# The flipped projection pairs of a mixing layer as merged 512-column matmuls over four PSUM banks

## What was changed

All nine pairs of a layer go through `merged` in four banks. Its first 256 columns of a bank hold the high-by-high and low-by-high passes, the other 256 the high-by-low pass. At the eviction ScalarE copies the second halves of two banks to SBUF (`crossing`) and VectorE adds them to the first halves (`summed`, `pair_sum`, `xq_sum`); each pair is evicted in two such halves, after features 0, 1 and after features 2, 3. The query pair uses banks 0 to 3, the key pair 4 to 7, the five pairs after them all banks 0 to 3, the cross-attention queries 0 to 3 and 4 to 7. Scalings that were part of an eviction become instructions of their own. `merged` gets waits ahead of single features (`free`), and the orders of ScalarE and VectorE are changed to suit.

```diff
-            def merged(r3, c, part, b, tiles=None, half_sem=None, fourth_free=None):
+            def merged(r3, c, part, b, tiles=None, half_sem=None, fourth_free=None, free=()):
@@ in some(ks, fs):
                     for f in fs:
                         if f == 3 and fourth_free is not None:
                             fourth_free()
+                        if part == 0 and f in free:
+                            free[f]()
                         for k in ks:
@@ TensorE, mixing
-                flipped(L3, m0, 0, A, tiles=tl)
-                flipped(L3, m0 + 1, 1, A, tiles=tl)
-                inv_turn(in_layer(l, ST_MIX), T_MIX, 6)
-                flipped(L3, m0 + 2, 0, B)
-                flipped(L3, m0 + 3, 1, B)
+                merged(L3, m0, 0, 0, tl)
+                merged(L3, m0 + 1, 1, 0, tl)
+                inv_turn(in_layer(l, ST_MIX), T_MIX, 7)
+                merged(L3, m0 + 2, 0, 4, fourth_free=lambda: pe.wait_ge(inv_ready, l * 3 + 5))
+                merged(L3, m0 + 3, 1, 4)
+                wait_dve("qT")
...
-                wide(L3, m0 + 5, 0, A)
-                wide(L3, m0 + 6, 1, A)
-
-                wait_dve("kT")
-                flipped(L3, m0 + 7, 0, B)
-                flipped(L3, m0 + 8, 1, B)
+                wide(L3, m0 + 5, 0, B)
+                wide(L3, m0 + 6, 1, B)
+                def summed(n):
+                    return {0: lambda: wait_dve(f"sum{n}a"), 2: lambda: wait_dve(f"sum{n}b")}
+                merged(L3, m0 + 7, 0, 0, free={0: lambda: wait_dve("f_hi"), 2: lambda: wait_act("v")})
+                merged(L3, m0 + 8, 1, 0, half_sem=pair_half)
                 wait_dve("cT")
                 scores(0, True).then_inc(l_pe.sem, l_pe.one("S0"))
 
-                wait_act("v")
-                flipped(L3, m0 + 9, 0, A)
+                merged(L3, m0 + 9, 0, 0, free=summed(0))
                 wait_dve("pn0")
                 prob_turn(0).then_inc(l_pe.sem, l_pe.one("PT0"))
-                flipped(L3, m0 + 10, 1, A)
+                merged(L3, m0 + 10, 1, 0, half_sem=pair_half)
                 wait_dve("PT0")
                 values(0).then_inc(l_pe.sem, l_pe.one("PV0"))
                 scores(1, True).then_inc(l_pe.sem, l_pe.one("S1"))
...
-                wait_act("zb")
-                flipped(L3, m0 + 15, 0, B)
+                merged(L3, m0 + 15, 0, 0, free=summed(3))
                 wait_dve("pn3")
                 prob_turn(3).then_inc(l_pe.sem, l_pe.one("PT3"))
-                flipped(L3, m0 + 16, 1, B)
+                merged(L3, m0 + 16, 1, 0, half_sem=pair_half)
                 wait_dve("PT3")
                 values(3).then_inc(l_pe.sem, l_pe.one("PV3"))
 
-                wait_dve("KT0")
+                wait_dve("sum4a")
                 wide(L3, m0 + 17, 0, A)
                 wide(L3, m0 + 18, 1, A)
-                wait_dve("KT1")
+                wait_dve("sum4b")
                 wide(L3, m0 + 19, 0, B)
@@ TensorE, cross-attention queries
-                flipped(L3, m0 + 27, 0, B)
+                merged(L3, m0 + 27, 0, 4)
                 l_pe.one("XQ2")
-                flipped(L3, m0 + 28, 1, B, half_sem=l_pe.sem)
+                merged(L3, m0 + 28, 1, 4, half_sem=l_pe.sem)
@@ ScalarE
+                def pair_cross(n):
+                    act.wait_ge(pair_half, 5 * l + n + 1)
+                    if n:
+                        wait_dve(f"sum{n - 1}a")
+                    did(crossing(0, q_tok[:, 0, :]), f"cross{n}a")
+                    used(L3, m0 + 8 + 2 * n)
+                    if n:
+                        wait_dve(f"sum{n - 1}b")
+                    did(crossing(2, q_tok[:, 1, :]), f"cross{n}b")
@@ VectorE
+                def pair_sum(n, dst):
+                    for half in range(2):
+                        wait_act(f"cross{n}{'ab'[half]}")
+                        did(nc.vector.tensor_tensor(dst[half], main_of(2 * half), tiles2(q_tok[:, half, :]), add),
+                            f"sum{n}{'ab'[half]}")
...
-                did(nc.vector.tensor_tensor(kTx[:, 0:4, :], two_banks(0), over(inv_mem, 4), mul), "KT0")
+                pair_sum(3, (kTx[:, 0:2, :], kTx[:, 2:4, :]))
                 wait_pe("S3")
                 did(masked(3), "soft3")
                 wait_act("exp3")
@@
                 did(values_rest(2, colsL[:, L_ATT:L_ATT + 4]), "oT_lo2")
+                wait_own("sum3b")
+                did(nc.vector.tensor_tensor(kTx[:, 0:4, :], kTx[:, 0:4, :], over(inv_mem, 4), mul), "KT0")
                 unit(17)
@@
                 did(nc.vector.tensor_tensor(accT[:, :, :], accT[:, :, :], zbT, mul), "y")
                 unit(18)
+                pair_sum(4, (kTx[:, 4:6, :], kTx[:, 6:8, :]))
+                wait_own("sum4b")
+                did(nc.vector.tensor_tensor(kTx[:, 4:8, :], kTx[:, 4:8, :], over(inv_mem, 4), mul), "KT1")
...
```

More of the change, by code:

```diff
@@ L79 @@
         "XQ2", "SX0", "SX1", "SX2", "PX0", "SX3", "PX1", "PX2", "PX3"]
-L_ACT = ["fexp", "fln", "v", "cT_hi", "zc", "exp0", "oT_hi0", "osq0", "exp1", "oT_hi1", "osq1", "exp2", "zb", "oT_hi2", "osq2", "exp3",
-         "yc_hi", "ysq", "oT_hi3", "osq3", "k_hi", "V1", "v_hi", "xq_hi0", "xq_hi1", "xq_hi2",
+L_ACT = ["q_cross", "k_cross", "fexp", "fln", "v", "cT_hi", "cross0a", "cross0b", "exp0", "cross1a", "cross1b", "oT_hi0", "osq0",
+         "exp1", "cross2a", "cross2b", "oT_hi1", "osq1", "exp2", "cross3a", "cross3b", "oT_hi2", "osq2", "exp3",
+         "cross4a", "cross4b", "oT_hi3", "osq3", "yc_hi", "ysq", "k_hi", "V1", "v_hi", "xq_cross0", "xq_cross1", "xq_hi0", "xq_hi1", "xq_cross2", "xq_hi2",
+         "xq_cross3", "xq_hi3",
          "xexp0", "xexp1", "PX0", "xexp2", "PX1", "xexp3", "PX2", "PX3"]
[L83 to L87, removed]
+L_DVE = ["inv_sq", "q_sum", "qT", "bcol", "k_sum", "kT", "f_lo", "f_hi", "f", "fabs", "logf", "cum", "cT", "sum0a", "sum0b", "pad", "soft0", "rinv0", "pn0", "PT0",
[5 rows of a table added]
          "xr3", "xn3", "PX2", "PX3"]
@@ L179, in program @@
         qT, kT = qkT[:, 0], qkT[:, 1]
+        xq = qkT[:, :, :, :].rearrange("p a k n -> p (a k) n")
         zcT = cu[:, 0].rearrange("p t n -> p (t n)").rearrange("p (c n) -> p c n", c=4)
@@ L247, in program @@
         inv_T, inv_ready = sem("inv_T"), sem("inv_ready")
+        pair_half = sem("pair_half")
         alibi_ready = sem("alibi_ready")
@@ L575, in merged @@
                         last = some(range(4), fs)
-                        if fs[0] == 0:
+                        if fs[0] == 0 and half_sem is not None:
                             last.then_inc(half_sem, 1)
@@ L841, in _ @@
                     fw = w_hi[:, slot(m0 + 4), k * F_STEP:k * F_STEP + P]
-                    mm(ps[:, 4, 0:S], fw, xT_hi[:, k, :], k == 0, False)
-                    last = mm(ps[:, 4, 0:S], fw, xT_lo[:, k, :], False, k == KT - 1)
+                    mm(ps[:, 0, 0:S], fw, xT_hi[:, k, :], k == 0, False)
+                    last = mm(ps[:, 0, 0:S], fw, xT_lo[:, k, :], False, k == KT - 1)
                 last.then_inc(unit_used, 1)
-                wait_dve("qT")
-                wide(L3, m0 + 5, 0, A)
-                wide(L3, m0 + 6, 1, A)
-                wait_dve("kT")
-                flipped(L3, m0 + 7, 0, B)
-                flipped(L3, m0 + 8, 1, B)
+                wide(L3, m0 + 5, 0, B)
[4 more added lines that the diff above has]
+                merged(L3, m0 + 8, 1, 0, half_sem=pair_half)
                 wait_dve("cT")
                 scores(0, True).then_inc(l_pe.sem, l_pe.one("S0"))
-                wait_act("v")
-                flipped(L3, m0 + 9, 0, A)
+                merged(L3, m0 + 9, 0, 0, free=summed(0))
                 wait_dve("pn0")
                 prob_turn(0).then_inc(l_pe.sem, l_pe.one("PT0"))
-                flipped(L3, m0 + 10, 1, A)
+                merged(L3, m0 + 10, 1, 0, half_sem=pair_half)
                 wait_dve("PT0")
@@ L862, in _ @@
                 scores(1, True).then_inc(l_pe.sem, l_pe.one("S1"))
-                wait_act("zc")
-                flipped(L3, m0 + 11, 0, B)
+                merged(L3, m0 + 11, 0, 0, free=summed(1))
                 wait_dve("pn1")
                 prob_turn(1).then_inc(l_pe.sem, l_pe.one("PT1"))
-                flipped(L3, m0 + 12, 1, B)
+                merged(L3, m0 + 12, 1, 0, half_sem=pair_half)
                 wait_dve("PT1")
@@ L873, in _ @@
                 tl = turns_before(l, 2)
-                wait_dve("u")
-                flipped(L3, m0 + 13, 0, A, tiles=tl)
+                wait_dve("sum2b")
+                merged(L3, m0 + 13, 0, 0, tl)
                 wait_dve("pn2")
                 prob_turn(2).then_inc(l_pe.sem, l_pe.one("PT2"))
-                flipped(L3, m0 + 14, 1, A, tiles=tl)
+                merged(L3, m0 + 14, 1, 0, tl, half_sem=pair_half)
                 wait_dve("PT2")
@@ L916, in _ @@
                 tl = turns_before(l, 3)
-                flipped(L3, m0 + 25, 0, A, tiles=tl)
-                flipped(L3, m0 + 26, 1, A, tiles=tl)
-                flipped(L3, m0 + 27, 0, B)
```

(138 more changed lines are left out.)

## The computation

```python
def second_block(x, mem, ...):
    for l in range(DEPTH_2):                                  # 2 layers
        x = x + 0.5 * swiglu(rmsnorm_2(x, g_ffn1[l]), w_ffn1_gu[l], w_ffn1_down[l])

        h = rmsnorm_2(x, g_mix[l])
        z = h @ w_mix_in[l]
        zb, zc, zv, zq, zk, zval, zf = jnp.split(z, SPLITS, axis=-1)   # 512 columns each, zf 8
        y_conv = zb * causal_depthwise_conv(zc * zv, w_conv[l])
        log_f = jax.nn.log_sigmoid((zf + b_f[l]).astype(jnp.float32))
        ...
        y_att = forgetting_attention(q, k, v, log_f)
        y = jnp.concatenate([rmsnorm_2(y_conv, g_conv_out[l]),
                             rmsnorm_2(y_att, g_att_out[l])], axis=-1)
        x = x + y @ w_mix_out[l]
        x = x + memory_cross_attention(rmsnorm_2(x, g_xattn[l]), rmsnorm_2(mem, g_mem[l]),
                                       w_xq[l], w_xkv[l], w_xo[l])
        x = x + 0.5 * swiglu(rmsnorm_2(x, g_ffn2[l]), w_ffn2_gu[l], w_ffn2_down[l])
    return rmsnorm_2(x, g_final)
```

## The kernel as it stood

| | |
|---|---|
| median of 3 runs | 1516.43 us (1516.24 to 1516.74) |
| profiled execution: own time | 1516.0 us |
| profiled execution: span | 1514.2 us |
| PE busy | 1502.2 us (99%), 8706 matmuls |
| DVE busy | 996.4 us (66%) |
| ACT busy | 769.9 us (51%) |
| chain that ended last | PE 96%, DVE 2%, ACT 1% |

### One profiled run, no edit

The page is one execution under the profiler, slowest core; times in us unless marked ns, Lnnn a source line. Parts: engine busy times, 40 slices in busy tenths (PEclk is TensorE's granted clock), DMA queues, the critical chain, the costliest instruction groups (busy, mean ns, idle before and its releaser), DMA issues.

```text
span 1514.2 us, 21907 instructions
## 1 busy us (share of the span) xinstructions
PE 1502.2 (99%) x8706; PEld 1316.1 (87%) x8706; DVE 996.4 (66%) x1053; ACT 769.9 (51%) x863; POOL 48.0 (3%) x80
## 2 busy tenths in 40 slices
PE   9999999999999999999999999999999999999997
PEld 8878888888888899989888888888899989888886
DVE  5666766657666666877666667666666786676656
ACT  5544644446444454646544445444445554554444
POOL 0200100000000000000100001000000000000000
PEclk9999999999999999999999999999999999999999
DMA  9546455554555554353455555555545354255553
GB/s 384 189 144 246 166 189 186 182 194 167 194 194 183 206 205 163 137 192 139 167 187 190 180 192 198 205 181 194 194 173 192 136 195 172 107 194 194 190 193 116
DMA packets 39805, 280.49 MB, mean 185 GB/s; under 512 B 4416, under 2 KB 4672, under 8 KB 6336
## 3 DMA queue, kind: packets, MB, share of 16 engines
q1 hardware_dynamic: 38736, 275.01, 50.8%
q10 hardware_dynamic: 1008, 4.60, 0.8%
HBM read 277.49 MB, written 2.10 MB: 185 GB/s over the span
## 4 chain that ended last, share of the span: by engine, by line
PE 96%; DVE 2%; ACT 1%; issue 0%; DMA 0%; POOL 0%; POOLq 0%; DVEq 0%; ACTq 0%
PE ps L383 93%; PE ps L602 1%; PE ps L594 1%; ACT w_hi L996 1%; PE ps L644 1%; DVE w_lo L1437 0%; ACT Pb L1049 0%; DMA cst<-consts_in 0%; PE ps L944 0%; DVE Pb L1489 0%; DVE Pb L1603 0%; DVE PTb L1600 0%; ACT L1049 0%; DVE res L1729 0%; PE ps L584 0%
## 5 line engine op out<-in xcount | busy, mean ns | idle before, releaser
L1437 DVE TENSOR_TENSOR w_lo<-raw,w_hi 128x2048 fp32r<-128x2048 f32 x252 | 576.2, 2290 | 276.9 <-ACT w_hi L996 276.3
L996 ACT ACTIVATE w_hi<-raw 128x2048 fp32r<-128x2048 f32 x253 | 484.2, 1915 | 339.6 <-PE ps L383 328.0
L383 PE MATMUL ps<-xT,w_hi 128*128 128x512 f32 (+1 forms) x3016 | 649.7, 342 | 0.0
L383 PEld LDWEIGHTS ps<-xT,w_hi 128*128 128x128 f32 x3016 | 513.5, 190 | 58.8 <-issue 0.2
L383 PE MATMUL ps<-xT,w_lo 128*128 128x256 f32 x2304 | 406.1, 283 | 0.0
L383 PEld LDWEIGHTS ps<-xT,w_lo 128*128 128x128 f32 x2304 | 345.7, 191 | 12.3
L383 PE MATMUL ps<-w_hi,sT_hi 128*128 128x512 f32 x576 | 186.3, 391 | 0.0
L383 PE MATMUL ps<-w_lo,sT_hi 128*128 128x512 f32 x576 | 185.5, 390 | 0.0
L383 PE MATMUL ps<-w_hi,sT_lo 128*128 128x512 f32 x576 | 185.3, 389 | 0.0
L383 PE MATMUL ps<-w_hi,xT 128*128 128x512 f32 x576 | 173.2, 392 | 0.8 <-ACT w_hi L1092 0.7
L383 PEld LDWEIGHTS ps<-w_hi,xT 128*128 128x128 f32 x576 | 107.5, 188 | 25.5 <-issue 1.9
(11 more groups left out here) (194 smaller groups left out, 877.3 us busy)
## 6 DMA issues: line engine op xcount, KB each, us to landing
raw<-stream_in SPq DMA_DIRECT2D x255, 1024.0 KB, 4.8
res<-x_in SPq DMA_DIRECT2D x2, 512.0 KB, 5.0
raw<-stream_in SPq DMA_DIRECT2D x2, 512.0 KB, 6.8
kTx<-mem_in SPq DMA_DIRECT2D x1, 1024.0 KB, 9.1
cu<-gate_bias_in SPq DMA_DIRECT2D x1, 1024.0 KB, 12.9
qk_tok<-post_gain_in ACTq DMA_DIRECT2D x1, 1024.0 KB, 5.0
kTx<-mem_in ACTq DMA_DIRECT2D x1, 1024.0 KB, 6.7
mem_kept<-kTx ACTq DMA_DIRECT2D x1, 1024.0 KB, 5.2
```

Of the source, the lines that this page charges most:

```text
L383: return nc.tensor.matmul(bank_ap, lh, rh, start=start, stop=stop)
L996: nc.scalar.activation(w_hi[:, slot(c), 0:width], raw[:, slot(c), 0:width], copy).then_inc(unit_hi, 1)
L1437: nc.vector.tensor_tensor(w_lo[:, slot(c), :], raw[:, slot(c), :], w_hi[:, slot(c), :].bitcast(F32), sub).then_inc(unit_lo, 1)
```

## A guess before measuring

The prediction took TensorE to set the time, with VectorE's order as a check. Per layer, a 4.6 us wait against about 1 us kept, query gain lost, was written as net 3.8, 7.6 in all: 1524.0 us, range 1515 to 1531.

## On the chip

The edit hardly moved the run time (+0.42%).

The changed kernel takes 1522.76 us (median of 6, 1521.88 to 1523.25), the kernel before 1516.26 us in the same comparison: ratio 1.0042, 95% interval 1.0032 to 1.0052. It is slower by 0.42%, 6.5 us.

What follows compares the result with a forecast made beforehand.

Steps and rivals of the forecast that it cites:

- What merging saves: TensorE, mixing-stage matmuls: about 0.012 us per merged matmul, about 3.3 us a layer, 6.6 in all, if TensorE never waits.
- The wait: Wide value projection waits for the last key pair's sum, behind softmax, convolution and unit 18 on VectorE: 4.6 us a layer.
- Earlier pairs keep about 1 us of their gain: Pairs before the wide value projection: about 1 us of what merging saves there survives.
- the query pairs: Cross-attention query pairs: their 0.7 us saving goes to a longer chain into the cross-attention scores.
- The waits that were feared between the pairs that share banks 0 to 3: Five middle pairs, where banks used to alternate: most waits fit behind scores and values; no size given.
- The other side: VectorE reaches the last key pair's sum early as its idle time closes up; 6.6 us gain stands, 1510; faster 0.14.

## Afterwards

### Why the prediction was right, and where two of its terms were off

The main cause is one wait. In each layer the wide value projection of the memory waits 4.6 us for the sum of the last key pair, which frees the banks that it needs, because VectorE does that sum behind the convolution and a whole weight unit. Soon after that wait TensorE runs at half clock, in layer 0 from about 637.5 to 641 us, and the stage becomes longer by another 1.6 us in layer 0 and 1.3 in layer 1. Together that is 12.3 us, against about 6.8 us by which the other stages of the two layers became shorter. With the first half of that sum moved up in VectorE's order, and nothing else, the kernel took 1510.17 us instead of 1522.76 and was faster than before the change (ratio 0.9961, interval 0.9947 to 0.9975).

- **What merging saves.** The prediction priced it at 0.012 us for each pair of 256-column matmuls made into one of 512, 6.6 us in all; its rows, not rounded, give 0.010 (0.95 / 4 - 0.91 / 4). In the trace 528 matmuls went, 264 a layer, and the two stages without the wait are 2.75 and 0.65 us shorter in layer 0. Of this, 0.32 us is a wait of TensorE for softmax work of VectorE (at 584.6 in the kernel before, where TensorE was not busy throughout) that is gone after. The other 3.1 us are 0.012 for each merged matmul, as forecast. The Trainium skill, "Perfetto Trace Analysis", section "Optimizing Tensor Performance", says that larger matmuls are more efficient than smaller ones. The trace agrees, but the size here is about 4%: four of 512 columns take 0.91 us and eight of 256 take 0.95.
- **The wait.** The prediction read it from the order of VectorE's instructions: the wide projection would wait for a sum behind the softmax of pair 3, the convolution and unit 18, 17.5 us after that softmax's start. It came 17.4 us after it (636.98 - 619.62). The prediction put the cost at 4.6 us a layer, against 12.9 us over the same stretch before; that stretch took 13.0 us (634.67 - 621.63), so the cost by this count was 4.3. Counted from the values to the projection it was 4.67. With only this kind of wait put into the old kernel, flipped pairs and all, the time was 1531.17 us against 1516.05: the merged matmuls are not needed for the loss.
- **The first term that was mis-sized:** "Earlier pairs keep about 1 us of their gain", and the query pairs none. The trace gives 2.4 us up to the softmax of pair 3, where the prediction's stretch of waiting begins, and 0.65 us. The waits that were feared between the pairs that share banks 0 to 3 did not come: scores and values stand between the pairs, and ScalarE's copy of a first half runs during the matmuls of the second (that of the last key pair at 628.83, its matmuls until 631.5). The same page of the Trainium skill, in the same section, advises to rotate independent groups of matmuls through different PSUM banks so that evictions overlap. Here five pairs in one set of banks, evicted by halves, ran without a listed wait of TensorE between 527 and 632 us as well; the one wait of 4.6 us came where VectorE was late.
- **The term that was missing:** the clock. In layer 0, after 4.6 us without work, TensorE's granted clock was still full when the projection began, and then stood at 0.50 of full, 1.2 GHz of 2.4, from about 637.5 until about 641; the matmuls started 0.42 us apart instead of 0.23, and the stage grew by 1.59 us. With 36 useless matmuls put into the wait the clock stayed at 1.00, the stage took 44.60 us where the kernel before took 44.61, and the kernel 1518.87 us. The Trainium skill, "TensorE: Matmul & The Clock Gate", section "What's actually happening", describes two rates, the lower one after idleness and the higher one released by activity. The trace agrees: 0.50 behind the wait, 1.00 where it was filled.
- **The sum.** The prediction's terms as stated add up to 4.6 - 1 = 3.6 us a layer, not to the 3.8 that it wrote. In layer 0, over its own stretches, the earlier pairs kept 2.4 us instead of 1, the query pairs 0.65 instead of nothing and the wait cost 4.3 instead of 4.6, while the clock took 1.6 that were not counted: 2.9 us. The errors went opposite ways, so the wait was foreseen, but that 1524 came so close to 1522.76 is in part luck.
- **The other side.** That VectorE would reach the sum early, and the gain stand at 1510 us, was the outcome held unlikely. It took one change in the order to make it true.

Not tried: whether the remaining 0.45 us, which the kernel with the sum moved up loses in the stage behind the wide projection, to the low part of weight unit 20, can be had back too.

### What to carry to other kernels

Where TensorE is busy throughout, price a change of shape by the distance between starts, and then look for the first wait that the new evictions put behind an unrelated instruction of another engine's queue. What counted here is the place of that eviction in the queue, not the engine's load: VectorE's 22.7 us of 25 were the same with and without the wait. Waits of 4.6 and 5.2 us took another 1.3 to 2.4 us each by the clock after them, so price that too, and move the one instruction that is waited for before giving up the change.

### What the runs showed of the hardware that was not expected

In layer 0 a wait of 4.6 us cost 6.3, and one of 5.2 us put into the kernel before cost 6.9 (5.3 + 1.6). The second part is not fixed: the same two waits in layer 1 were followed by losses of 1.3 and 2.4 us. The slow matmuls fell together with a burst of loads at 451 GB/s, which looked like contention. With TensorE kept busy during the wait, by 36 matmuls whose result nobody reads, the burst was as strong (442 GB/s) and the matmuls were at full pace.
